# The modulation matrices: from TensorE row products to multiply-and-sum on VectorE

**Profiler page.** The page is one execution under the profiler, slowest core; times in us unless marked ns, Lnnn a source line. Parts: engine busy times, 40 slices in busy tenths (PEclk is TensorE's granted clock), DMA queues, the critical chain, the costliest instruction groups (busy, mean ns, idle before and its releaser), DMA issues.

```text
span 1980.0 us, 28488 instructions
## 1 busy us (share of the span) xinstructions
PE 1919.8 (97%) x11940; PEld 1070.5 (54%) x11940; DVE 689.7 (35%) x1472; ACT 372.2 (19%) x776; POOL 115.0 (6%) x98
## 2 busy tenths in 40 slices
PE   7999999999998999999989988999999999999998
PEld 6577866577865765776756544232323233333332
DVE  3364414354413573434449943010101010101112
ACT  3322102222103232234320012010101010101011
POOL 0000010000010000000016620000000000000000
PEclk9999999999999999999999998999999999999999
DMA  9255574264673316533323135999989999999993
GB/s 359 94 218 208 222 296 170 95 245 182 243 290 128 128 43 246 191 159 128 127 106 126 45 149 202 365 378 376 374 374 375 374 369 382 366 379 364 389 368 143
DMA packets 44037, 483.98 MB, mean 244 GB/s; under 512 B 5108, under 2 KB 6772, under 8 KB 10328
## 3 DMA queue, kind: packets, MB, share of 16 engines
q1 hardware_dynamic: 39136, 471.73, 59.2%
q10 hardware_dynamic: 4248, 9.07, 1.3%
q0 software_dynamic: 576, 2.10, 0.3%
HBM read 479.07 MB, written 10.10 MB: 247 GB/s over the span
## 4 chain that ended last, share of the span: by engine, by line
PE 88%; DVE 6%; DMA 3%; issue 1%; ACT 1%; ACTq 1%; POOL 0%; DVEq 0%; SPq 0%
PE bank L921 20%; PE bank L579 14%; PE bank L951 12%; PE bank L874 8%; PE bank L886 4%; PE bank L738 3%; PE bank L571 3%; PE bank L564 3%; PE bank L744 3%; PE bank L592 2%; PE bank L1000 2%; DMA arena<-bias_rows 1%; PE bank L1095 1%; PE bank L560 1%; PE bank L1028 1%; PE bank L935 1%
## 5 line engine op out<-in xcount | busy, mean ns | idle before, releaser
L921 PE MATMUL bank<-arena 128*32 128x512 f32 x4096 | 457.3, 592 | 0.0
L579 PE MATMUL bank<-arena 128*128 128x256 f32 x1408 | 313.3, 382 | 0.0
L921 PEld LDWEIGHTS bank<-arena 128*32 128x32 f32 x4096 | 136.1, 110 | 300.3 <-issue 300.3
L579 PEld LDWEIGHTS bank<-arena 128*128 128x128 f32 x1408 | 265.5, 190 | 54.2 <-issue 15.8
L951 PE MATMUL bank<-arena 128*32 128x512 f32 x2112 | 238.2, 595 | 0.0
L2077 DVE TENSOR_TENSOR arena<-arena,bank 128x256 f32<-128x256 f32 x64 | 27.0, 421 | 562.1 <-ACT arena L1447 511.6
L874 PE MATMUL bank<-arena 128*128 128x256 f32 x704 | 153.7, 379 | 0.1
L874 PEld LDWEIGHTS bank<-arena 128*128 128x128 f32 x704 | 133.6, 190 | 21.8 <-issue 4.1
L951 PEld LDWEIGHTS bank<-arena 128*32 128x32 f32 x2112 | 62.9, 109 | 133.3 <-issue 132.7
L1447 ACT ACTIVATE arena<-bank 128x256 f32<-128x256 f32 x64 | 24.6, 385 | 517.5 <-PE bank L921 517.4
L2323 POOL TENSOR_TENSOR arena<-arena 128x512 f32<-128x512 f32 x64 | 81.3, 1270 | 293.4 <-DVE arena L2131 290.9
(11 more groups left out here) (446 smaller groups left out, 1894.4 us busy)
## 6 DMA issues: line engine op xcount, KB each, us to landing
arena<-in_wgu SPq DMA_DIRECT2D x88, 2048.0 KB, 10.2
arena<-in_w SPq DMA_DIRECT2D x46, 2048.0 KB, 8.1
arena<-in_wdn SPq DMA_DIRECT2D x88, 1024.0 KB, 9.6
arena<-in_modw SPq DMA_DIRECT2D x24, 2048.0 KB, 9.3
arena<-in_wf SPq DMA_DIRECT2D x11, 3072.0 KB, 10.4
arena<-in_flt_deltas ACTq DMA_DIRECT2D x2, 1024.0 KB, 11.7
slot_rows<-arena ACTq DMA_DIRECT2D x7, 192.0 KB, 3.5
cst<-in_consts SPq DMA_DIRECT2D x1, 1162.0 KB, 7.7
```

The costliest lines, as they stand in the source:

```text
L579: ins = mm(bank[b][:, j * S:(j + 1) * S], w[:, col:col + P], hT[:, k, :], start=(k == 0), stop=(k == KT - 1))
L921: ins = mm(bank[w % 2][32 * j:32 * j + 32, :], hTe[:, k, TOK * b:TOK * b + TOK], wslot[SLOT[c]][:, k, :], start=(k == 0), stop=(k == KT - ...
```

**Old kernel.**

- median of three runs: 1982.12 us (1980.96 to 1983.53)
- span of the profiled execution: 1980.0 us
- TensorE busy: 1919.8 us, 97%
- VectorE, ScalarE, GpSimd busy: 689.7, 372.2, 115.0 us
- first block, both layers: from the start to about 614 us
- granted clock of TensorE, mean: 0.984 of full speed

**Reference program.**

```python
def adaln(c, w, b):                      # w: (1024, 3072), four times
    m = jax.nn.silu(c.astype(jnp.float32)) @ w + b
    shift, scale, gate = jnp.split(m, 3, axis=-1)
    return shift[:, None, :], scale[:, None, :], gate[:, None, :]

def first_block(x, ...):                 # two layers
    for l in range(DEPTH):
        h = rms_norm(x, pre_norm[l], NORM_EPS)
        proj = h @ w_in[l]
        q, k, v, z_a, u_h, z_h, g_a, g_h = jnp.split(proj, splits, axis=-1)
        o = rms_norm(diff_attention(q, k, v, lam, rel_bias), subln[l], SUBLN_EPS)
        y_a = o * (1.0 - lam_init) * silu(z_a)
        hv, hx1, hx2 = jnp.split(short_conv3(u_h, ...), 3, axis=-1)
        z = fft_long_conv(hv, filt[:, 0], ...) * hx1
        z = fft_long_conv(z, filt[:, 1], ...) * hx2
        m = sigmoid(g_a) * (y_a @ w_pa[l]) + sigmoid(g_h) * (z * silu(z_h) @ w_ph[l])
        x = x + rms_norm(m @ w_out[l], post_norm[l], NORM_EPS)
```

**Change tried.** The modmul and mod steps go from TensorE, ScalarE and GpSimd. The host lays each modulation chunk out transposed: a chunk holds 512 output values as four pieces of 128 partitions by 1024. silu(c) is broadcast to all partitions by one DMA of 512 KB ahead of w2 and passed through ScalarE once. VectorE makes 128 values of mods by one tensor_tensor_reduce over 1024 elements, `modulate`, 48 in each layer. The list in layer_steps gives the group after which each piece stands, ahead of the `after` steps of that group. SyncE's wait for a used-up m chunk is now for VectorE's fourth piece of it (mod_sum), in the same place of the same order. VectorE's part of heads_out is split: the wait for the transposes and yaT move to heads_turn, after group 21.

```diff
-GROUPS_1 = 36 + MOD_CHUNKS
+GROUPS_1 = 36
...
+    parts = {}
+    for at, n in enumerate([7,8,9,10, 11,11,12,12, 13,13,14,14, 14,15,15,15, 16,16,16,18, 18,19,19,20, 20,20,21,21, 22,22,22,23, 23,23,24,25, 26,27,28,29, 30,30,31,31, 32,32,33,33]):
+        parts.setdefault(n, []).append((at // 4, at % 4))
     out = [("norm", 0, 0), ("lam_in", 0, 0)]
     for n, step in enumerate(g):
-        c, h = step[1:]
-        if c >= 4 and h == 0:
-            m = c - 4
-            out.append(("modmul", m, 0))
-        if step == g[-1]:
-            out.append(("mod", 0, 0))
         out.append(step)
+        out += [("modulate", m, q) for m, q in parts.get(n, [])]
         out += after.get(n, [])
...
             sp.dma_start(ev[:, :], a["vec2"]).then_inc(sm["ev_landed"], 16)
+            sp.dma_start(silu_c, a["c"].partition_broadcast(P)).then_inc(sm["ev_landed"], 16)
...
-                    sp.wait_ge(sm["grp_ps"], l * GROUPS_1 + LOAD_END[n - RING])
+                    if LOADS[n - RING][0] == "w":
+                        sp.wait_ge(sm["grp_ps"], l * GROUPS_1 + LOAD_END[n - RING])
+                    else:
+                        sp.wait_ge(sm["mod_sum"], l * MOD_CHUNKS + LOAD_END[n - RING])
...
-                    elif name == "modmul":
-                        ...
-                        for k in range(KT):
-                            r = slice(32 * (k % 4), 32 * (k % 4) + 32)
-                            ins = mm(bank[n % 2][r, :], band[:, k, 31 - c:63 - c], ring[at % RING][:, k * 512:(k + 1) * 512],
-                                     start=(k < 4), stop=(k >= 4), skip_group_check=True)
...
-                                F(band[:, :, 31:32], ev[:, E_C:E_C + 8].unsqueeze(2), ACT.Silu).then_inc(sm["c_ready"], 1)
+                                F(silu_c, silu_c, ACT.Silu).then_inc(sm["c_ready"], 1)
...
+                    elif name == "modulate":
+                        at = PLACE[("m", c)]
+                        if h == 0:
+                            dve.wait_ge(landed[at % RING], l * (16 * LOADS_1 // RING) + 16 * (at // RING + 1))
+                        if l + c + h == 0:
+                            dve.wait_ge(sm["c_ready"], 1)
+                        w = ring[at % RING][:, h * D:(h + 1) * D]
+                        col = (l * MOD_CHUNKS + c) * 4 + h
+                        ins = v.tensor_tensor_reduce(out=w, in0=w, in1=silu_c, scale=1.0, scalar=0.0, op0=ALU.mult, op1=ALU.add,
+                                                     accum_out=mods[:, col:col + 1])
+                        if h < 3:
+                            link(ins)
+                        else:
+                            ins.then_inc(sm["mod_sum"], 1)
+                            dve.wait_ge(sm["mod_sum"], l * MOD_CHUNKS + c + 1)
...
                         ins.then_inc(sm["on_ready"], 1)
+                        dve.wait_ge(sm["on_ready"], l + 1)
+                    elif name == "heads_turn":
                         for i in range(2):
                             out_of(l, ("proj", ZA, i))
...
-    g["modw"] = mw.reshape(4, KT, P, 3, 2, 512).transpose(0, 3, 4, 2, 1, 5).reshape(24, P, CH)
+    g["modw"] = mw.reshape(4, D, 6, 4, P).transpose(0, 2, 4, 3, 1).reshape(24, P, CH)
+    g["c"] = i["c_2"][0]
```

More of the change, by code:

```diff
@@ L106 @@
 STEPS = layer_steps()
-GROUP = {step: n for n, step in enumerate(s for s in STEPS if s[0] in ("proj", "modmul"))}
+GROUP = {step: n for n, step in enumerate(s for s in STEPS if s[0] == "proj")}
 assert len(GROUP) == GROUPS_1
 YSQ = {GROUP[("proj", WO0 + i, t)]: 2 * t + i + 1 for t in range(TT) for i in range(2)}
-LOAD_END = [max(n for (name, c, _), n in GROUP.items() if name == {"w": "proj", "m": "modmul"}[kind] and c == chunk) + 1
+LOAD_END = [max(n for (name, c, _), n in GROUP.items() if c == chunk) + 1 if kind == "w" else chunk + 1
             for kind, chunk in LOADS]
@@ L260, in model @@
         tmp = view(att + 3072, 2, 512)
-        modsum = view(att + 4096, 512)
-        band = view(att + 4608, KT, 63)
-        modout = view(att + 5120, 2, 512)
+        silu_c = view(att + 4096, D)
         biasr = view(LOW + 3072, 4, TT, S)
@@ L357, in model @@
                 on_ready yt_ps ya_ready
-                macc_used mod_ps mod_in mask_landed gb_in gb_ps gb_ready
+                mod_sum mask_landed gb_in gb_ps gb_ready
                 gla_ps gla_act gla_in gla_done cl_ready fsc_ps fsc_ready fpr_ready fw_ready ft_ps fpt_ready fva_ps
@@ L537, in _ @@
                         if l:
-                            pe.wait_ge(sm["macc_used"], l)
+                            pe.wait_ge(sm["ya_ready"], l)
                         mm(bank[7][:, 0:2], ones, small[:, 0:2], start=True, stop=True).then_inc(sm["lam_ps"], 1)
@@ L1255, in _ @@
                             if l + h == 0:
-                                act.wait_ge(sm["ev_landed"], 16)
-                                F(band[:, :, 31:32], ev[:, E_C:E_C + 8].unsqueeze(2), ACT.Silu).then_inc(sm["c_ready"], 1)
+                                act.wait_ge(sm["ev_landed"], 32)
+                                F(silu_c, silu_c, ACT.Silu).then_inc(sm["c_ready"], 1)
                         elif c in (ZA, ZH):
@@ L1266, in _ @@
                         ins.then_inc(free[n % 2], 1)
[L1267 to L1276, removed]
                     elif name == "f_sine":
@@ L1560, in _ @@
             link(v.memset(small[:, :], 0.0))
-            link(v.memset(band.rearrange("p a b -> p (a b)"), 0.0))
             v.memset(small[:, 95:96], 1e-6).then_inc(sm["x_ready"], 1)
@@ L1825, in _ @@
             link.restart()
-            dve.wait_ge(sm["macc_used"], DEPTH)
-            dve.wait_ge(sm["ev_landed"], 16)
+            dve.wait_ge(sm["ev_landed"], 32)
             link(v.tensor_tensor(mods[:, :], mods[:, :], ev[:, E_MB:E_MB + 96], ALU.add))
@@ L2301, in _ @@
             link = Chain(pool, sm["pool_chain"])
[L2303 to L2313, removed]
             pool.wait_ge(sm["xt_ps"], 16)
```

**Effect.** Run time went up by 0.89%.

The changed kernel takes 1999.6 us (median of four runs, 1995.9 to 2003.1) against 1982.3; the ratio is 1.0089, 95% interval 1.0074 to 1.0103. It is slower by 17 us. Its profiled execution has a span of 2000.2 us, 20.2 more than the one of before. L571 is a PA or PH group, L588 the bias, L634 the step turn, and L1560 a piece on VectorE.

What follows compares the result with a forecast made beforehand. TensorE, busy 97% of the span, was taken as the bound. Per layer -23.9 + 22.2 + 8.1 = +6.4 us, twice +12.8, with the start +14.0: profiled 1980.0 becomes 1994.0, median 1996, range 1970 to 2010.

Steps and rivals of the forecast that it cites:

- Removed: TensorE's chain: the modmuls, the stand before WO0 and the mod step go, 23.9 us per layer.
- A piece: VectorE: one 1024-element reduction with sum read and step takes 1.27 us, bounds 1.2 and 2.2; 96 pieces, 122 us.
- Rival 3: VectorE: a piece takes 2.2 us, adding 25 us for a total of 2020; chance 0.08.
- A load behind an m load: SyncE's queue: a w load issued 0.4 us after an m load lands about 12.4 us after m's issue.
- Rival 2: SyncE's queue: the w load lands as if alone, 7.4 us after its issue; total 1959; chance 0.15.
- The waits: TensorE per layer: 6.0 at group 12, 4.8 at 16, 9.3 at 20, 2.0 at WO0, 0.1 at mix(0); 22.2 us.
- The clock: TensorE after the waits at groups 12, 16 and 20: three falls of 2.7 us, 8.1 us a layer; lower bound none.
- The layer's sum: Each layer of the first block: removed work, waits and clock falls give -23.9 + 22.2 + 8.1 = +6.4 us.
- The start: Before the bias: 512 KB more queued ahead of w2 cost 1.2 us, bounds 0 and 2.
- Rival 1: TensorE: the clock holds or falls rarely, with the same waits; total 1983.5; chance 0.12.
- Rival 4: TensorE: the waits do not arise at all and the change does what it is shaped for; total 1940; chance 0.07.
- the split: heads_out on VectorE: without it VectorE, and SyncE with it, would wait for the transposes after group 21; no size given.

Runs made afterwards that it cites:

- warm: Changed kernel with products nobody reads filling TensorE's waits for ZA, GA0 and GH0; ratio 1.0040 to the kernel before.
- short: Changed kernel with each VectorE piece cut to 128 of its 1024 elements, order and waits unchanged; ratio 0.9993 to the kernel before.
- w_first: Changed kernel with SyncE issuing each pair's weight chunk ahead of its modulation chunk, from m2 on; ratio 0.9916 to the kernel before.
- piece_at_17: Changed kernel with the fourth piece of m4 after group 17 instead of 18, ahead of dft(1,1); ratio 1.0098 to the kernel before.
- before_c: Kernel before with only the 512 KB broadcast of c added to SyncE's queue ahead of w2; ratio 1.0027 to the kernel before.
- placed: Changed kernel with weight loads first in each pair, broadcast of c behind w4, and pieces at other places; 1948.5 us, ratio 0.9818.
- no_split: Changed kernel with VectorE's part of the heads in one step again, after group 18; ratio 1.0314 to the kernel before.

**Why the prediction was right, point by point.**

The forecast was 1996, slower; measured 1999.6, within the range of 1970 to 2010 and within the forecast's own of 1986 to 2007. Term by term, first layer:

- *Removed,* 23.9 us a layer: that work is gone. It adds up with the other terms (below).
- *A piece,* 1.27 us with its step: 1225 ns, the next one 1.26 to 1.27 later. Rival 3 falls.
- *A load behind an m load,* 12.4 after the m load's issue: 12.65 for w6 (12.28 from its own issue, 0.37 later). Rival 2, that it lands as if alone, falls: the m loads themselves took 7.8 at the median. The ring order that the Trainium skill ("DMA: Bandwidth & Descriptors", Queues, rings and completion order) states for one queue is what the trace shows.
- *The waits:* group 12 6.0 foretold, 6.30 measured; group 16 4.8 and 4.83 (0.84 ahead of turn and 3.99); group 20 9.3 and 9.72; group 22 0 and 0; WO0 2.0 and 2.32. Together 22.2 (with 0.1 for mix(0)) and 23.2. The load w15, foretold in time by under 1 us, came 0.24 us late in the second layer.
- *The clock:* here two things were off. A fall costs 1.4 to 1.9 us in this layer, not 2.7: ZA's group took 8.79 instead of 7.0, GA0's 8.56, the two of GH0 15.88 instead of 14.01. And there is a fourth fall: the wait of 2.3 us ahead of WO0 was enough (the four groups took 29.41, against 7.11 for the first and about 28.0 in all before). Together 6.5 where I had put 8.1. In the second layer the three groups took 9.80, 9.10 and 16.18, which is 2.7 for the first and 2.0 to 2.2 for the others, and there the same wait of 2.3 ahead of WO0 brought no fall (7.10).
- *The layer's sum:* 23.2 + 6.5 - 23.9 = +5.8, foretold +6.4, measured +5.6 and +5.4.
- *The start:* 1.2 foretold with a bound of 2, and 3.8 in the profile. The mis-sized term is here. The bias rows landed 1.3 later (47.66 against 46.35), which was the term; what the forecast left out is the clock at this wait: the products behind it took 6.3 instead of 3.8. Run warm, with the same start, took 3.8, so the 2.5 us are a cost of some executions and not of all.
- *The second block:* taken as unchanged; 5.5 longer in the profile of after. From the transposes that open the second block (L516) to the end it is 1363.9 in before (616.08 to 1980.0), 1369.4 in after and in short, 1363.6 in w_first, 1366.7 in piece_at_17 and 1366.1 in before_c. It goes with no part of the change that I can name, and what makes it stays open. The medians stand 17.3 apart, not 20.2, and most of the difference between forecast and profile is this.
- *What is luck:* the layers were put 1.8 us too high together and the start 2.6 too low. Without the second block the profile would be at 1994.7 against the 1994.0 foretold; that the terms, off by up to 3 us each, cancel so well is in part luck.

Rival 1, that the clock holds, is refuted by the windows, and run warm shows what it was worth: 10 us, where 12 lay between it and the forecast. Rival 4, in which no waits arise, has its time (about 1940) nearly reached by run placed, at 1948.5, but not by this change. The mechanism is shown by the pair of w_first (order alone, 34 us) and short (work alone, 19 us). That the split "earns its place" was said of the changed kernel and is shown by no_split.

What the prediction did not see is how the waits cover each other: it took group 22 as harmless, and it is harmless only while group 20 waits. One wait taken away gave nothing (piece_at_17).

**What to carry to other kernels.**

When an engine takes over work that frees a buffer, look at who issues the next load into that buffer and what stands behind it on the issuing queue: a wait that comes later holds back every load behind it, here 2 MB of weights 12 us from their use. Issue first what the busiest engine needs, and put the last piece of a buffer where the engine that does it is early, not behind its longest chain. Before removing one wait, work out when the next thing behind it would be ready without it.

**What was not expected of the hardware.**

- A wait of TensorE of 2.3 us was enough for a fall of the clock, but did not always bring one. In after it was followed by 0.60 of full speed over 292 to 296 us in the first layer, where the wait ended at 290.88, and by none in the second, where the clock was at 1.00 throughout 594 to 604 us and the wait ended at 597.50. At the bias the clock was at 0.51 by 46 to 48 us, after a wait of 3.9.
- What a fall cost did not follow from the length of the wait, but from how long the clock stayed low once TensorE had begun again; why that differed is open. At group 12 of the first layer (wait 6.30 us) the clock was at 0.50 by 136 us, TensorE began at 138.26 and was at full speed before 142: 8.79 us for the group. In the second layer (wait 6.23) TensorE began at 443.41, the clock was at 0.50 until 448 and at 0.80 over 448 to 450, and the group took 9.80.
- In w_first the DMA engines were busy all the time from 254 to 260 us and moved only 254 to 279 GB/s, instead of 410 or more. This was not followed up.
